# Chunk products of a gated linear-attention mixer spread over four quarters of the TensorE array

## What was changed

Three things change. The order of the 32 products now alternates `q` fastest together with `e`. For the odd heads (`q` = 1) the result of `t{j}` from level 1 on, and the second inverse `xt` at all levels, are written to the other partition half, so that the rows and columns of the array that a product uses follow `e ^ q` in some groups. VectorE moves the odd heads' halves across when `xt` is first made and back when it is finished (two operations on 64 partitions in place of one on 128, the last result going to the tile `lm`, called `xf`); the output products of odd heads come out turned too, and ScalarE turns them back. Names of splits on GpSimd whose lists were empty are removed.

```diff
+        xf = lm[:, 8:16, :]
...
-            HEADS = [(q, t) for q in range(2) for t in range(4)]
-            BLOCKS = [(q, m, t) for q in range(2) for m in range(NHALF) for t in range(4)]
+            HEADS = [(q, t) for t in range(4) for q in range(2)]
+            BLOCKS = [(q, m, t) for m in range(NHALF) for t in range(4) for q in range(2)]
...
-            def in_blocks(first_bank, left, right, start=True, stop=True):
+            def in_blocks(first_bank, left, right, turned=False, from_turned=False):
...
-                        mm = pe.matmul(pb[first_bank + q][64 * e:64 * e + 64, o:o + 64], left(q, m, t, e),
-                                       right(q, m, t, e), start=start, stop=stop)
+                        src, dst = e ^ (q & from_turned), e ^ (q & turned)
+                        mm = pe.matmul(pb[first_bank + q][64 * dst:64 * dst + 64, o:o + 64], left(q, m, t, src),
+                                       right(q, m, t, src), start=True, stop=True)
...
+            def solved(q, m, t, e):
+                return of_block(lm if q else xt, q, m, t, e)
...
-                in_blocks(0, block(lm), block(xi) if j else eye).then_inc(S("rw_t"), 1)
+                in_blocks(0, block(lm), block(xi) if j else eye, turned=j > 0).then_inc(S("rw_t"), 1)
...
-                    in_blocks(2, block(xt), block(tp))
-                in_blocks(0, block(tp), block(xt)).then_inc(S("rw_x"), 1)
+                    in_blocks(2, block(xt), block(tp), from_turned=True)
+                in_blocks(0, block(tp), block(xt), turned=True, from_turned=True).then_inc(S("rw_x"), 1)
...
-                                   of_token(a_rm, q, m, t, e), of_block(xt, q, m, t, e), start=True, stop=True)
+                                   of_token(a_rm, q, m, t, e), solved(q, m, t, e), start=True, stop=True)
...
-            in_blocks(2, block(xt), block(gm)).then_inc(S("rw_xmv"), 1)
+            in_blocks(2, solved, block(gm)).then_inc(S("rw_xmv"), 1)
...
-                    dst = pb[q][64 * e:64 * e + 64, (4 * m + t) * 64:(4 * m + t) * 64 + 64]
+                    to = 64 * (e ^ q)
+                    dst = pb[q][to:to + 64, (4 * m + t) * 64:(4 * m + t) * 64 + 64]
...
-            for q, t in HEADS:
-                f = slice(64 * q, 64 * q + 64)
-                for c in range(1, 4):
-                    m, e = divmod(c, 2)
+            for c in range(1, 4):
+                m, e = divmod(c, 2)
+                for q, t in HEADS:
+                    f = slice(64 * q, 64 * q + 64)
...
-            for q in range(2):
-                dst = ys_v.rearrange("p m (t q d) -> p m t q d", t=4, q=2)[:, :, :, q, :]
-                act.activation(dst, pb[q][:, :].rearrange("p (m t d) -> p m t d", m=2, t=4),
+            for q, dst, src in ((0, slice(0, P), slice(0, P)), (1, slice(0, 64), slice(64, P)),
+                                (1, slice(64, P), slice(0, 64))):
+                y = ys_v.rearrange("p m (t q d) -> p m t q d", t=4, q=2)[dst, :, :, q, :]
+                act.activation(y, pb[q][src, :].rearrange("p (m t d) -> p m t d", m=2, t=4),
...
+            HALVES = ((slice(0, 64), slice(64, P)), (slice(64, P), slice(0, 64)))
...
-                        ins = dve.tensor_tensor(xt[:, g, :], lm[:, g, :], eye, ALU.add)
+                    dve.tensor_tensor(xt[:, 0:8, :], lm[:, 0:8, :], eye, ALU.add)
+                    for here, there in HALVES:
+                        ins = dve.tensor_tensor(xt[there, 8:16, :], lm[here, 8:16, :], eye[here, :, :], ALU.add)
...
+                else:
+                    dve.tensor_tensor(xt[:, 0:8, :], bank(0, 8), xt[:, 0:8, :], ALU.add)
+                    for here, there in HALVES:
+                        ins = dve.tensor_tensor(xf[there, :, :], bank(1, 8)[here, :, :], xt[here, 8:16, :], ALU.add)
```

More of the change, by code:

```diff
@@ L85 @@
 assert _n == 4 * (12 + 8 + 2), _n
-POOL_SPLITS = ((), ())
 WEAVE_2 = {"xs": 5, "bm": 5, "st": 6, "row": 3, "a0": 2, "a1": 2, "a2": 2, "a3": 0, "f0": 4, "f1": 3}
-POOL_SPLITS_2 = ()
 BEFORE_2 = {}
@@ L484, in _ @@
             pool.dma_start(small_w[:, 1, :], io["rw_g2"]).then_inc(S("rw_small"), 16)
[L485 to L496, removed]
             pool.wait_ge(S("rw_small"), 64)
@@ L505, in _ @@
                                    ALU.mult).then_inc(S("rw_lm"), 1)
-            split_behind(BEFORE["x5"], POOL_SPLITS[1])
             pool.wait_ge(S("ret_sin"), 1)
@@ L569, in _ @@
             rsqrt(gm_s[:, 30:32], gm_s[:, 26:28], "gm_ms", AGAIN["gm_ms"][1] + 1, "gm_rt")
-            split_behind(-4, POOL_SPLITS_2, "z", BEFORE_2)
             rsqrt(dt_s[:, 11, 0, 12:16], dt_s[:, 11, 0, 4:8], "ssm_ms", AGAIN["ssm_ms"][1] + 1, "ssm_rt")
@@ L1601, in behind @@
                     merged_rw[0] += 1
[L1602 to L1606, removed]
                 ahead(FIRST["ret"] + done)
@@ L1692, in _ @@
                 dve.wait_ge(S("rw_x"), j)
-                for q in range(2):
-                    g = slice(8 * q, 8 * q + 8)
-                    if j < LEVELS - 1:
+                if j < LEVELS - 1:
+                    for q in range(2):
+                        g = slice(8 * q, 8 * q + 8)
                         dve.tensor_tensor(xi[:, g, :], bank(2 + q, 8), xi[:, g, :], ALU.add)
-                    ins = dve.tensor_tensor(xt[:, g, :], bank(q, 8), xt[:, g, :], ALU.add)
+                        ins = dve.tensor_tensor(xt[:, g, :], bank(q, 8), xt[:, g, :], ALU.add)
+                else:
+                    dve.tensor_tensor(xt[:, 0:8, :], bank(0, 8), xt[:, 0:8, :], ALU.add)
+                    for here, there in HALVES:
+                        ins = dve.tensor_tensor(xf[there, :, :], bank(1, 8)[here, :, :], xt[here, 8:16, :], ALU.add)
                 ins.then_inc(S("rw_xd"), 1)
@@ L1729, in _ @@
                     behind(f"s{c}")
-            dve.wait_ge(S("rw_y"), 2)
+            dve.wait_ge(S("rw_y"), 3)
             dve.wait_ge(S("rw_yp"), 2)
@@ L2023, in behind_2 @@
             def behind_2(step):
[L2024 to L2028, removed]
                 ahead(FIRST["z"] + BEFORE_2[step] // 4)
```

## The program it belongs to

```python
def step(S, inp):                                  # over 256 tokens
    r_t, k_t, v_t, w_t, kk_t, a_t = inp
    sa = jnp.einsum('bhvk,bhk->bhv', S, -kk_t)
    S = (S * w_t[:, :, None, :]
         + sa[..., None] * (kk_t * a_t)[:, :, None, :]
         + v_t[..., None] * k_t[:, :, None, :])
    y = jnp.einsum('bhvk,bhk->bhv', S, r_t)
    return S, y
...
y = group_norm_heads(y, RW_GN_EPS) * lnx_w.reshape(H, N) + lnx_b.reshape(H, N)
```

## Where the time went without the edit

| quantity | before |
|---|---|
| time, median of 3 runs | 1176.18 us |
| time of the profiled execution | 1175.32 us |
| its span | 1173.2 us |
| PE busy | 1105.7 us (94%) |
| DVE, ACT, POOL busy | 690.8, 542.1, 174.8 us |
| chain that ended last, by engine | PE 84%, DVE 9%, ACT 3% |
| chain that ended last, L776 | 3% of the span |
| PE busy, 116 to 130 us / 175 to 190 us | 10.35 of 14 us / 15.00 of 15 us |
| granted TensorE clock in these stretches | 0.88 / 1.00 |

### Its profile

One profiled execution on the slowest core, in us unless ns is written; L12 is line 12 of the kernel. 1 busy time (PEld: TensorE's weight loads), 2 busy tenths in 40 slices (PEclk: granted clock), 3 DMA queues, 4 the chain that ended last, 5 costly groups with the idle time before them and its releaser, 6 DMA issues.

```text
span 1173.2 us, 20286 instructions
## 1 busy us (share of the span) xinstructions
PE 1105.7 (94%) x8562; PEld 1013.0 (86%) x8562; DVE 690.8 (59%) x785; ACT 542.1 (46%) x576; POOL 174.8 (15%) x149
## 2 busy tenths in 40 slices
PE   6989899999979999997999999899999899999986
PEld 6968788989969999887999988689987799998875
DVE  6777544468756777645544444568866554544455
ACT  5484024343456666435444433535752465444342
POOL 1001253000002221100322210150000021322000
PEclk8999999999979999998999999889998999999989
DMA  8534132344535555553555554635442465555540
GB/s 259 181 108 144 38 92 92 109 153 161 195 130 171 186 180 179 181 200 115 185 179 179 179 191 168 213 131 168 156 144 72 143 219 184 180 179 180 198 160 36
DMA packets 125295, 185.29 MB, mean 158 GB/s; under 512 B 3184, under 2 KB 96672, under 8 KB 125232
## 3 DMA queue, kind: packets, MB, share of 16 engines
q1 hardware_dynamic: 123264, 177.73, 46.3%
q0 software_dynamic: 1968, 6.65, 1.7%
HBM read 183.31 MB, written 1.05 MB: 157 GB/s over the span
## 4 chain that ended last, share of the span: by engine, by line
PE 84%; DVE 9%; ACT 3%; issue 2%; POOL 1%; DMA 1%; SPq 0%; DVEq 0%; POOLq 0%; ACTq 0%
PE bank L588 43%; PE bank L614 27%; PE bank L664 4%; PE bank L776 3%; DVE w_lo L1482 2%; DVE xbc_f L2014 1%; PE bank L1091 1%; DMA w_raw<-in_w_in 1%; ACT w_hi L1129 1%; PE bank L989 1%; ACT xn L1165 1%; POOL norm_s L467 1%; POOL lm L504 1%; DVE kk L1622 1%; DVE x_lo L1526 1%
## 5 line engine op out<-in xcount | busy, mean ns | idle before, releaser
L1482 DVE TENSOR_TENSOR w_lo<-w_raw,w_hi 128x2048 fp32r<-128x2048 f32 x167 | 394.6, 2370 | 271.8 <-ACT w_hi L1129 271.6
L588 PE MATMUL bank<-x_hi,w_hi 128*128 128x256 f32 x1392 | 400.6, 288 | 9.3 <-DVE x_lo L1526 8.2
L588 PE MATMUL bank<-x_lo,w_hi 128*128 128x256 f32 x1392 | 398.5, 286 | 0.0
L588 PE MATMUL bank<-x_hi,w_lo 128*128 128x256 f32 x1392 | 398.3, 286 | 0.0
L1129 ACT ACTIVATE w_hi<-w_raw 128x2048 fp32r<-128x2048 f32 x167 | 318.4, 1915 | 144.2 <-DMA w_raw<-in_ffn_w_down 86.6
L588 PEld LDWEIGHTS bank<-x_hi,w_hi 128*128 128x128 f32 x1392 | 272.1, 196 | 11.4 <-issue 6.4
L588 PEld LDWEIGHTS bank<-x_lo,w_hi 128*128 128x128 f32 x1392 | 272.2, 196 | 0.0
L588 PEld LDWEIGHTS bank<-x_hi,w_lo 128*128 128x128 f32 x1392 | 272.0, 195 | 0.0
L614 PE MATMUL bank<-w_hi,x_hi 128*128 128x512 f32 x224 | 92.6, 413 | 9.6 <-DVE w_lo L1482 5.2
L614 PE MATMUL bank<-w_lo,x_hi 128*128 128x512 f32 x224 | 89.5, 400 | 0.0
L614 PE MATMUL bank<-w_hi,x_lo 128*128 128x512 f32 x224 | 89.4, 399 | 0.0
(11 more groups left out here) (404 smaller groups left out, 1373.9 us busy)
## 6 DMA issues: line engine op xcount, KB each, us to landing
w_raw<-in_w_in SPq DMA_DIRECT2D x45, 1024.0 KB, 5.1
w_raw<-in_ffn_w_up SPq DMA_DIRECT2D x44, 1024.0 KB, 5.2
w_raw<-in_ffn_w_down SPq DMA_DIRECT2D x33, 1024.0 KB, 4.9
w_raw<-in_ffn_w_gate SPq DMA_DIRECT2D x22, 1024.0 KB, 5.3
w_raw<-in_w_out SPq DMA_DIRECT2D x12, 1024.0 KB, 4.9
w_raw<-in_w_branch_ret SPq DMA_DIRECT2D x4, 1024.0 KB, 5.2
w_raw<-in_ple_w_gate SPq DMA_DIRECT2D x4, 1024.0 KB, 5.0
w_raw<-in_w_branch_rw SPq DMA_DIRECT2D x2, 1024.0 KB, 5.0
```

The costliest lines, as they stand in the source:

```text
L588: mm = pe.matmul(dst, w[:, w_slot, c0:c0 + P], x, start=(first and n == 0), stop=(last and n == 2))
L1482: dve.tensor_tensor(w_lo[:, u % RING, :], w_raw[:, u % RING, :], w_hi[:, u % RING, :], ALU.subtract).then_inc(lo_split, 1)
```

## Timing with the edit

Faster: a run takes 1.0% less time than it did.

The changed kernel took 1162.65 us, the median of 4 runs (1162.13 to 1164.89); the kernel before took 1175.85 us over its 4 runs beside it. The ratio is 0.9899, with a 95% interval of 0.9883 to 0.9914. The change gives 13.2 us by the medians.

The account below looks back on a forecast made before the run. TensorE was taken to set the end unless another engine's wait opens. Savings of 5.9, 1.6, 1.6 and 3 us, less about 0.6 us added on VectorE, net 11.5 us; with 2 us given back, likeliest 1166 us, range 1160 to 1174.

Parts of the forecast that it names:

- Two quarters at 26 to 31 ns a record: Groups alternating two quarters take 2.01 or 1.69 us for 64 records, against about 58 ns each on one quarter; so two overlap.
- Nine level groups from 1.95 to 1.3 us, 5.9 us: Nine groups of chunk products at L776, in the level steps of the inverse, gain from four quarters: -5.9 us.
- The estimate of 20 ns a record: Pace assumed for products on four quarters; 58 ns each would give 15 ns a record, and 20 was taken.
- Three pairwise groups, 1.6 us: Three `against` groups on the chain go from 1.69 to about 1.2 us: -1.6 us.
- Products with a_rm and the outputs, 1.6 us: The products with a_rm and the output products together gain about 1.6 us.
- The gain of 0.3 us forecast for those products: The L869 products gain 0.3 us, counted with the states in a term of -3 us.
- The three state groups, 2.7 us: State products (L854, L855) go from one quarter to two, 1.86 to 0.95 us three times; -3 us together with L869.
- Taken off, 0.6 us for VectorE's extra operation and 2 us for additions that outlast the filler: About 0.6 us for one VectorE operation ahead of level 1's wait for lm; 2 us where VectorE's adds outlast filler.
- The strongest way to the other side: Products issue in order, four quarters bring nothing, same-quarter neighbours in tp·xt cost 0.85 us five times: 1180 us; slower, chance 0.06.
- The longer idle time ahead of level 1: Part of the slower case: longer idle ahead of level 1, whose product already took 3.45 us instead of 2.01, costs 2 us more.

## Review

### Why the prediction was right

Forecast were 1166 us, with a range of 1160 to 1174, and a gain of about 10 us (9.5 by its terms); measured were 1162.65 us and 13.2 us.

The main cause is the one forecast: a 64x64 product runs beside those on other quarters of the array, and the pace of a group follows the number of quarters that its neighbours use. By their starts, records of one quarter come every 58 ns, of two on the diagonal every 30 ns (64 in 1.89 us), of four every 15 ns (64 in 0.95 us). Both halves of the change are needed for the level groups. With the order alone the kernel took 1169.9 us, 4.9 us less than before, and a level group kept its 1.9 us; with the turning alone it took 1174.04 us, no measurable difference, and the group held PE 1.7 us; with both it took 0.95 us and the kernel 13.2 us less. The Trainium skill says as much in TensorEngine Tiling (Array Packing), Key Properties: different tiles can load weights and multiply in parallel. The trace agrees, with nearly a factor of four between one quarter and four (58 to 15 ns).

Point by point:

- *Two quarters at 26 to 31 ns a record, the lower end from 1.69 us for 64.* That row was misread: the 1.69 us were for the 61 records on the chain, and the first pairwise group took 1.84 us for its 64 (108.54 to the filler at 110.38), 29 ns each. The conclusion, that two quarters overlap, is not touched.
- *Nine level groups from 1.95 to 1.3 us, 5.9 us.* Under-sized: by their starts each of the nine steps became 0.92 to 1.00 us shorter, 8.5 us in all. The estimate of 20 ns a record was too slow; the 15 ns that the prediction worked out for four quarters is what they reach.
- *Three pairwise groups, 1.6 us.* Over-sized: each did shrink by 0.75 us (1.91 to 1.16 us for the first), but the ones ahead of level 1 stand in front of a wait for VectorE and the one behind the last update in front of another. Only the one at level 5 counted whole, 0.75 us.
- *Products with a_rm and the outputs, 1.6 us.* They gave 0.75 us and 1.65 us; 0.4 us of the second was lost again in the products behind the outputs, where PE stood still for 0.75 us with no cause that the profile shows. The gain of 0.3 us forecast for those products did not come.
- *The three state groups, 2.7 us.* The first two groups gave 0.7 us each, the third none, since PE then waits 0.6 us for VectorE's addition, which stands behind a weight split. In place of it came something not forecast: the granted clock, which had fallen to half for 3 us behind the second group, stayed up, and the filler there took 5.9 us in place of 7.4. Whether the order of the states keeps the clock up is open. With that order alone changed in the kernel before, the clock stayed up and the gain was 3.5 us; with it alone taken back from the changed kernel, the clock fell again, but the kernel took 1164.5 us, 1.9 us more, of which the groups alone explain 1.4; and in one further kernel with the old order the clock did not fall.
- *Taken off, 0.6 us for VectorE's extra operation and 2 us for additions that outlast the filler.* Ahead of level 1 the two shorter pairwise groups brought little, because VectorE's additions there wait for its weight splits: from the first pairwise group to these additions it was 0.55 us less, and from the first of these additions, five now in place of four, to level 1 it was 0.79 us more. The way to level 1 is thus 0.24 us longer. Behind the last update 0.96 us was lost: its products are ready earlier, VectorE is still splitting a weight unit, and three additions follow where there were two. At level 3 it was 0.4 us, and there too the additions stood behind a weight split.

The strongest way to the other side was that products issue in order, so that four quarters bring nothing and neighbours on one quarter stall. It did not come: the group that stays on the diagonal, with same-quarter neighbours, kept 2.06 us. The longer idle time ahead of level 1 did come, 5.40 us in place of 3.38, and the clock was at half there before and after; but the group itself is short enough now that the step from level 1's first product to its first update still gained 1.0 us (5.94 to 4.94).

So the direction and the mechanism were right. What was mis-sized are the level groups, 2.6 us too little; the clock behind the states, 1.5 us that had no term; the state groups, 1.3 us too much; and the pairwise groups, 0.85 us too much. The last two offset part of the first two, so that the forecast came within 3.4 us is partly luck.

### What to carry to other kernels

Where many small products follow one another, list for each group which rows and columns of the array neighbours use, and order them so that as many quarters as possible alternate; where the data's place forbids it, half the blocks can be stored on the other partition half, at the price of one extra small operation at either end (0.7 to 0.8 us each on VectorE here). Then look at who waits next: here VectorE took back the gain at every step where its additions or its weight splits ended last. Look at the granted clock behind a changed group too, since it can move the time as much as the group does, here 1.5 us beside 0.7; take its cause as open until several profiles show it.

### What the runs showed of the hardware

Two quarters that share their rows overlap as well as two on the diagonal: before the change the first pairwise group took 1.84 us for 64 records by its starts, 29 ns each, a level group 1.88 us, and one quarter alone takes 58 ns a record. Products are not started strictly in the order of the program: the first of a later group, on a free quarter, began at 220.14 us while earlier ones on busy quarters began up to 220.31 us. The Trainium skill has it otherwise in TensorE: Matmul & The Clock Gate, Part 3 (What overlaps and what doesn't): matmuls start in program order; here the measurement decides.

The pace goes on rising up to four quarters: 64 records start within 0.95 us, about a quarter of the 3.7 us that 58 ns a record would make. Behind the outputs, now on four quarters, PE stood still without a releaser; timeline of the changed kernel:

```profile
207.81 0.98 PE L858 MATMUL bank<-st,pm 64*64 64x64 f32 x37
209.54 0.50 PE L858 MATMUL bank<-st,pm 64*64 64x64 f32 x10 [0.75 <-issue]
```

It showed again, 0.99 us long, in the changed kernel with only the states' order put back, and not in the kernel before with the new order alone, where the outputs keep two quarters. What PE waits for there stays open.
